# Last stage of a three-layer transformer program: the second block's last products by column halves, and the work behind them reordered

### Which function is being tuned?

```python
def second_block(x, ...):
    for l in range(DEPTH_2):
        ...
        x = x + merged @ w_out[l]
        h2 = _rmsnorm(x, norm_mlp[l])
        x = x + jnp.square(jax.nn.relu(h2 @ w_ff1[l])) @ w_ff2[l]
    return _rmsnorm(x, norm_final)

def _rmsnorm(x, g):
    x32 = x.astype(jnp.float32)
    y = x32 * lax.rsqrt(jnp.mean(x32 * x32, axis=-1, keepdims=True) + EPS)
    return (y * g.astype(jnp.float32)).astype(x.dtype)
```

### What was edited?

TensorE makes block 1's last twelve products (512 columns each) as twelve of columns 0 to 255 of the panel and twelve of columns 256 to 511, the latter into a second bank of PSUM (tile `n00`), with a semaphore behind each half. VectorE takes block 1 in two pieces: the first addition still covers all 512 columns of the panel's bank (whose upper half holds the sum up to the weight half before), the second adds the other bank's 256 columns. ScalarE squares three pieces instead of two. VectorE, no longer GpSimd, adds up the sums of squares; GpSimd takes only the power, and scales columns 0 to 383 of block 0. VectorE scales columns 384 to 1023 of both blocks, both at its end; ScalarE scales columns 0 to 383 of block 1 and stores them itself, while SyncE stores the other three pieces.

```diff
+LAST_SPLIT = 384
+        ss_parts = st(252, 4)
...
             (SyncE)
+            results = out.rearrange("(b p) d -> b p d", p=P)
+            sp.wait_ge(first_rows_high, 1)
+            sp.dma_start(results[0][:, 0:LAST_SPLIT], tok[:, 0, 0:LAST_SPLIT]).then_inc(stored, 16)
             for b in range(NB):
-                for c, ready in enumerate((result_high, result_ready)):
-                    cs = slice(c * 512, (c + 1) * 512)
-                    sp.wait_ge(ready, b + 1)
-                    sp.dma_start(out.rearrange("(b p) d -> b p d", p=P)[b][:, cs], tok[:, b, cs]).then_inc(stored, 16)
+                cs = slice(LAST_SPLIT, D)
+                sp.wait_ge(result_ready, b + 1)
+                sp.dma_start(results[b][:, cs], tok[:, b, cs]).then_inc(stored, 16)
...
             (TensorE, low_weights)
-                                             stop=(i == len(halves) - 1 and k == 3))
+                                             stop=(i == len(halves) - 1 - (by_block and b == 1) and k == 3))
...
             (TensorE, last weight half)
                         wait_parts(part, half)
-                        for b in range(NB):
+                        second, _ = tile_for(part, "n00")
+                        for b, cs, to, ended in ((0, slice(0, 512), ps[:, 0, :], first_block_done), (1, slice(0, 256), ps[:, 1, 0:256], done),
+                                                 (1, slice(256, 512), second[:, 0:256], last_half_done)):
+                            own = cs.start > 0
                             for k in range(4):
                                 high, low = (t[:, 4 * i + k, b * P:(b + 1) * P] for t in of)
-                                pe.matmul(ps[:, b, 0:width], high, hi[:, k, :], start=False, stop=False)
-                                pe.matmul(ps[:, b, 0:width], high, lo[:, k, :], start=False, stop=False)
-                                mm = pe.matmul(ps[:, b, 0:width], low, hi[:, k, :], start=False, stop=(k == 3))
-                            mm.then_inc(done if b else first_block_done, 1)
+                                pe.matmul(to, high, hi[:, k, cs], start=(own and k == 0), stop=False, skip_group_check=cs.stop == 256)
+                                pe.matmul(to, high, lo[:, k, cs], start=False, stop=False, skip_group_check=cs.stop == 256)
+                                mm = pe.matmul(to, low, hi[:, k, cs], start=False, stop=(k == 3), skip_group_check=cs.stop == 256)
+                            mm.then_inc(ended, 1)
...
             (ScalarE)
-            for b in range(NB):
-                act.wait_ge(last_columns, b + 1)
-                act.wait_ge(squares, 4 * LAYERS + 4 + b)
-                act.activation(unused, x[:, b, 512:D], ACT.Square, scale=D ** -0.5, accum_out=ss_last[:, b:b + 1]).then_inc(squares, 1)
-                act.wait_ge(last_root, b + 1)
-                act.activation(tok[:, b, 0:512], tok[:, b, 0:512], ACT.Identity, scale=rstd[:, b:b + 1]).then_inc(result_high, 1)
+            pieces = ((0, 512, 1024), (1, 512, 768), (1, 768, 1024))
+            for n, (b, s, e) in enumerate(pieces):
+                act.wait_ge(last_columns, n + 1)
+                if n:
+                    act.wait_ge(last_squares, n)
+                act.activation(unused[:, 0:e - s], x[:, b, s:e], ACT.Square, scale=D ** -0.5, accum_out=ss_parts[:, n:n + 1])\
+                   .then_inc(last_squares, 1)
+            act.wait_ge(last_root, 2)
+            act.activation(tok[:, 1, 0:LAST_SPLIT], tok[:, 1, 0:LAST_SPLIT], ACT.Identity, scale=rstd[:, 1:2]).then_inc(result_high, 1)
+            act.wait_ge(result_high, 1)
+            act.dma_start(out.rearrange("(b p) d -> b p d", p=P)[1][:, 0:LAST_SPLIT], tok[:, 1, 0:LAST_SPLIT]).then_inc(stored, 16)
...
             (VectorE, finish)
+                v.wait_ge(squares, 4 * LAYERS + 4)
+                v.tensor_scalar(ss, ss, 1.0, EPS, ALU.mult, ALU.add)
                 v.drain()
                 buffer = panel[last.turn("panel", "down1")[0]]
-                for b in range(NB):
-                    if b == 0:
-                        v.wait_ge(first_block_done, 1)
-                    else:
-                        panel_of(v, last, "down1")
-                    v.scalar_tensor_tensor(x[:, b, 512:D], buffer[:, b, :], rstd_sq[:, b:b + 1], x[:, b, 512:D], ALU.mult, ALU.add)
-                    v.drain().then_inc(last_columns, 1)
-                    v.tensor_tensor(tok[:, b, 512:D], x[:, b, 512:D], gain[:, 512:D], ALU.mult)
-                    v.drain()
-                for b in range(NB):
+
+                def last_piece(b, s, e, of, to):
+
+                    v.scalar_tensor_tensor(x[:, b, s:to], of, rstd_sq[:, b:b + 1], x[:, b, s:to], ALU.mult, ALU.add)
+                    v.drain().then_inc(last_columns, 1)
+                    v.tensor_tensor(tok[:, b, s:e], x[:, b, s:e], gain[:, s:e], ALU.mult)
+                    v.drain()
+
+                def last_sums(b, piece):
+
+                    v.wait_ge(last_squares, piece + 1)
+                    if b:
+                        v.tensor_scalar(ss_last[:, b:b + 1], ss_parts[:, piece:piece + 1], ss[:, b:b + 1], ss_parts[:, 1:2], ALU.add, ALU.add)
+                    else:
+                        v.tensor_scalar(ss_last[:, b:b + 1], ss_parts[:, piece:piece + 1], ss[:, b:b + 1], None, ALU.add)
+                    v.drain().then_inc(last_sum, 1)
+
+                def last_rows(b):
+
                     v.wait_ge(last_root, b + 1)
-                    v.tensor_scalar(tok[:, b, 512:D], tok[:, b, 512:D], rstd[:, b:b + 1], None, ALU.mult).then_inc(result_ready, 1)
+                    v.tensor_scalar(tok[:, b, LAST_SPLIT:D], tok[:, b, LAST_SPLIT:D], rstd[:, b:b + 1], None, ALU.mult).then_inc(result_ready, 1)
+
+                v.wait_ge(first_block_done, 1)
+                last_piece(0, 512, 1024, buffer[:, 0, :], 1024)
+                last_sums(0, 0)
+                panel_of(v, last, "down1")
+                last_piece(1, 512, 768, buffer[:, 1, :], 1024)
+                v.wait_ge(last_half_done, 1)
+                last_piece(1, 768, 1024, tile[last.turn("tile", "n00")[0]][:, 0:256], 1024)
+                last_sums(1, 2)
+                last_rows(0)
+                last_rows(1)
...
             (GpSimd)
-            g.wait_ge(squares, 4 * LAYERS + 4)
-            g.tensor_scalar(ss, ss, 1.0, EPS, ALU.mult, ALU.add)
-            g.drain()
             for b in range(NB):
-                at = slice(b, b + 1)
-                g.wait_ge(squares, 4 * LAYERS + 4 + b + 1)
-                g.tensor_tensor(ss_last[:, at], ss_last[:, at], ss[:, at], ALU.add)
-                g.drain()
-                g.tensor_tensor(rstd[:, at], ss_last[:, at], half_power[:, 0:1], ALU.pow).then_inc(last_root, 1)
+                g.wait_ge(last_sum, b + 1)
+                g.tensor_tensor(rstd[:, b:b + 1], ss_last[:, b:b + 1], half_power[:, 0:1], ALU.pow).then_inc(last_root, 1)
+                if b == 0:
+                    g.wait_ge(last_root, 1)
+                    first_rows = tok[:, 0, 0:LAST_SPLIT]
+                    g.tensor_tensor(first_rows, first_rows, rstd[:, 0:1].broadcast_to([P, LAST_SPLIT]), ALU.mult).then_inc(first_rows_high, 1)
```

More of the change, by code:

```diff
@@ L525, in block_kernel @@
         first_block_done = sem("first_block_of_last_panel_done")
+        last_half_done = sem("second_half_of_second_block_done")
         last_columns = sem("last_columns_of_result_ready")
+        last_squares = sem("squares_of_last_columns_ready")
+        last_sum = sem("sum_of_last_squares_ready")
         last_root = sem("last_row_rstd_ready")
+        first_rows_high = sem("first_columns_of_first_rows_ready")
         result_high = sem("first_half_of_result_ready")
```

### What does the profiler show before the change?

One profiled execution on the slowest core, in us unless ns is written; L12 is line 12 of the kernel. 1 busy time (PEld: TensorE's weight loads), 2 busy tenths in 40 slices (PEclk: granted clock), 3 DMA queues, 4 the chain that ended last, 5 costly groups with the idle time before them and its releaser, 6 DMA issues.

```text
span 1157.1 us, 15957 instructions
## 1 busy us (share of the span) xinstructions
PE 1141.3 (99%) x6207; PEld 950.2 (82%) x6207; DVE 823.7 (71%) x1245; ACT 586.4 (51%) x736; POOL 137.2 (12%) x152
## 2 busy tenths in 40 slices
PE   7999999999999999999999999999999999999997
PEld 6888777787998777878888888998777878888886
DVE  5565656666689899787777454599899787777443
ACT  6445565644436666633555333525776534555332
POOL 1222231100003143000000000003234000000000
PEclk9999999999999999999999999999999999999999
DMA  9545543457545668654555555545677654655640
GB/s 362 193 171 206 194 186 121 175 185 275 171 153 201 208 182 223 195 183 163 184 190 197 212 188 188 177 152 216 187 213 220 182 182 146 218 183 186 217 161 37
DMA packets 35323, 219.34 MB, mean 190 GB/s; under 512 B 3888, under 2 KB 5680, under 8 KB 10928
## 3 DMA queue, kind: packets, MB, share of 16 engines
q1 hardware_dynamic: 32800, 204.67, 50.6%
q0 software_dynamic: 1728, 12.58, 5.8%
q10 hardware_dynamic: 720, 1.06, 0.3%
HBM read 217.25 MB, written 1.05 MB: 189 GB/s over the span
## 4 chain that ended last, share of the span: by engine, by line
PE 81%; issue 15%; DVE 1%; ACT 1%; DVEq 1%; DMA 1%; POOL 0%; POOLq 0%; ACTq 0%
PE panel L921 35%; PE panel L925 17%; PE panel L992 5%; PE tile L1006 4%; PE panel L995 3%; PE panel L969 3%; PE panel L968 3%; PE panel L967 3%; PE heads_out L1346 1%; PE heads_out L1200 1%; PE tile L1260 1%; PE tile L1369 1%; PE tile L1366 1%; DMA area<-in_x_columns_dram 1%; DVEq L2058 1%
## 5 line engine op out<-in xcount | busy, mean ns | idle before, releaser
L630 DVE TENSOR_TENSOR ring_parts<-ring,ring_parts 128x2048 fp32r<-128x2048 f32 (+2 forms) x172 | 389.8, 2271 | 161.5 <-ACT ring_parts L596 155.6
L596 ACT ACTIVATE ring_parts<-ring 128x2048 fp32r<-128x2048 f32 (+2 forms) x184 | 346.8, 1888 | 255.1 <-PE panel L925 203.8
L921 PE MATMUL panel<-ring_parts,hT 128*128 128x512 f32 (+2 forms) x1344 | 329.2, 392 | 4.0 <-issue 2.7
L921 PEld LDWEIGHTS panel<-ring_parts,hT 128*128 128x128 f32 x1344 | 241.2, 189 | 60.3 <-issue 12.7
L921 PE MATMUL panel<-ring_parts,area_parts 128*128 128x512 f32 x736 | 178.5, 391 | 0.0
L925 PE MATMUL panel<-ring_parts,hT 128*128 128x512 f32 (+2 forms) x672 | 170.4, 388 | 0.0
L921 PEld LDWEIGHTS panel<-ring_parts,area_parts 128*128 128x128 f32 x736 | 138.1, 188 | 29.5
L925 PEld LDWEIGHTS panel<-ring_parts,hT 128*128 128x128 f32 x672 | 121.2, 188 | 25.5 <-issue 2.5
L992 PE MATMUL panel<-hT,ring_parts 128*128 128x512 f32 x512 | 129.9, 393 | 0.0
L2205 DVE SCALAR_TENSOR_TENSOR area<-area,cw 128x256 f32<-128x256 f32 x240 | 104.7, 497 | 2.9
L992 PEld LDWEIGHTS panel<-hT,ring_parts 128*128 128x128 f32 x512 | 91.6, 189 | 16.0
(11 more groups left out here) (248 smaller groups left out, 1133.0 us busy)
## 6 DMA issues: line engine op xcount, KB each, us to landing
ring<-in_w_layers_dram SPq DMA_DIRECT2D x140, 1024.0 KB, 4.9
ring<-in_w_first_dram SPq DMA_DIRECT2D x38, 1024.0 KB, 5.0
ring_parts<-in_w_layers_dram POOLq DMA_DIRECT2D x12, 1024.0 KB, 8.7
ring<-in_w_first_dram SPq DMA_DIRECT2D x5, 512.0 KB, 10.1
area<-in_second_bias_dram SPq DMA_DIRECT2D x8, 320.0 KB, 3.2
ring<-in_w_layers_dram SPq DMA_DIRECT2D x4, 560.0 KB, 4.0
area<-in_first_bias_dram SPq DMA_DIRECT2D x4, 384.0 KB, 4.4
area<-in_later_bias_dram SPq DMA_DIRECT2D x1, 1536.0 KB, 12.2
```

What stands on the lines that cost most here:

```text
L596: act.activation(ring_lo[:, SLOTS + hi, 0:w], ring[:, slot, 0:w], ACT.Copy).then_inc(high_ready, 1)
L630: g.tensor_tensor(ring_lo[:, slot, 0:w], ring[:, slot, 0:w], ring_lo[:, SLOTS + hi, 0:w], ALU.subtract).then_inc(low_ready, 1)
L921: pe.matmul(ps[:, b, 0:width], t[:, 4 * i + k, b * P:(b + 1) * P], hi[:, k, :], start=(i == k == 0 and t is of[0]), stop=False)
```

### How fast was the old version?

| | before |
|---|---|
| median of 3 runs (lowest to highest) | 1159.21 us (1157.47 to 1159.25) |
| the profiled execution's own time | 1158.94 us |
| its span | 1157.1 us |
| TensorE (PE) busy | 1141.3 us, 99% of the span |
| VectorE (DVE) busy | 823.7 us, 71% |
| ScalarE (ACT) busy | 586.4 us, 51% |
| GpSimd (POOL) busy | 137.2 us, 12% |
| granted TensorE clock, mean | 0.996 |
| the four stores of the result | 256 KB each, median 2.0 us from issue to landing |

### What happened to the run time?

The edit hardly moved the run time (+0.16%).

| | before | after |
|---|---|---|
| median of 21 runs (lowest to highest) | 1157.91 us (1157.33 to 1159.73) | 1160.47 us (1158.87 to 1161.45) |
| the profiled execution's own time, its span | 1158.94, 1157.1 us | 1159.13, 1157.3 us |
| tail: start of block 0's addition on VectorE to the end of the span | 1148.01 to 1157.1: 9.09 us | 1146.56 to 1157.3: 10.74 us |

The ratio is 1.0016, with a 95% interval from 1.0009 to 1.0022: the changed kernel is about 1.9 us slower, within the 0.2% that was called no change, but not on the side of the forecast, and 1160.47 us lies outside the range.

What follows compares the result with a forecast made beforehand. TensorE, busy 99%, was taken as the bound, the change acting only behind its last products. A result at 1153.7 instead of 1154.02 us, plus 0.1 to 0.3 from stores, made a 0.3 to 0.6 us gain: 1158.7 us, between 1157.2 and 1159.9.

Steps and rivals of the forecast that it cites:

- The last products end 0.16 us later: Block 1's last products on TensorE: twenty-four of 256 columns take 2.88 us for 2.71, ending near 1150.85 instead of 1150.69.
- VectorE is free for the last half just behind the products, near 1151.1: After block 0's work, a full-width addition of 0.75 us and a gain product, VectorE can add block 1's last 256 columns.
- GpSimd's product: GpSimd's scaling of block 0's 384 columns should take about 0.75 us and end before the second root is wanted.
- Sum and handovers 0.3 us: Between the last square with its accumulator and block 1's root, which would start near 1152.5 instead of 1152.68 us.
- The last stores return 0.1 to 0.3 us: At the program's end, stores leaving from two queues may return this much, though block 0's larger store leaves just ahead.
- 0.2% is hardly to be had: From last product to end takes 6.4 us, 3.1 of it the store, so a gain of 2.3 us is unlikely.
- the slowdown by crowding and a stretched product: At the end, VectorE stretches GpSimd's product, the second root waits and stores crowd: 2.5 us, giving 1161.7; slower had chance 0.04.

Runs made afterwards that it cites:

- the seventh: The changed kernel with the column split undone and block 0's columns 384 to 1023 scaled early on ScalarE: ratio 1.0004 to the kernel before, tail 9.61 us.
- the two with padding: 30 idle instructions more on VectorE, 20 on GpSimd: in the changed kernel 1.0009, with split undone and early store 0.9994, against the kernel before.

### Why was the prediction wrong?

The measured outcome: 0.16% slower by the ratio, about 1.9 us. The medians, 1160.47 us for 1157.91, lie further apart; at an equal mean clock of TensorE (0.999 or more) it took 1159.24 us for 1157.6. The forecast was 0.3 to 0.6 us faster, counted from 1159.21 us, the median of three executions, which 21 put at 1157.91; so what tells against it is the direction, more than the distance from 1158.7 us.

The main cause of the slowdown is the loading of instructions, 0.91 us, for which the prediction had no term. The change lengthened VectorE's program from 1726 to 1735 recorded instructions and shortened GpSimd's from 203 to 198, and so a boundary of VectorE's instruction loading came to lie in front of the last gain product, and an 8 KB transfer of instructions amid the last stores. With 30 idle instructions more on VectorE and 20 on GpSimd, and nothing else changed, the tail (from block 0's addition to the end) fell from 10.74 to 9.83 us; it was 9.09 before the change. That idle instructions take this much away is measured; that what they move is the loading of instructions is read from where the standstills lie and from the instruction transfers that moved with them. The rest is the column split (0.63 us) and a store that leaves too late (0.22 us); these two were undone together. Alone they gave about as much: with the products whole again the root of block 1 came 0.93 us earlier, some 0.36 of it the standstill, which then lay behind it; with block 0's columns 384 to 1023 stored early the stores took 0.23 us less. The sum: 9.09, less 0.11 by which the tail is shorter with all three out of the way, plus 0.63, 0.22 and 0.91, is 10.74. Each term comes from single profiles, good to about 0.1 us.

- **"The last products end 0.16 us later": right.** They came 0.12 us apart and ended 0.15 us later.
- **"VectorE is free for the last half just behind the products, near 1151.1": the step that failed first.** Counted from block 0's addition that was 3.1 us; it took 3.8. The prediction had counted the sum for block 0 ahead of block 1's first addition and that addition's full 0.75 us, and both came nearly so (the addition began 1.97 us behind block 0's, for 1.9). What it had wrong is the gain product of 256 columns behind them: it began 0.2 us later and took 0.85 us instead of about 0.4, while GpSimd scaled 384 columns; with GpSimd idle, a product of the same size took 0.43. All four kernels with the split show the 0.85; no run took GpSimd's scaling away alone. The prediction had thought of VectorE stretching GpSimd's work, and not of the other direction; GpSimd's product took 0.83 us where 0.75 was expected. So VectorE came to the second half 0.95 us after it was complete. With the instruction loading out of the way in both, the last scaling ended 6.51 us after block 0's addition with the split, and 5.88 with the products whole again (and block 0's columns 384 to 1023 scaled early on ScalarE): 0.63 us.
- The Trainium skill, GPSIMD Engine Reference, section "Key points", says that GpSimd shares its SBUF interfaces with VectorE and that VectorE instructions with two SBUF inputs contend. The trace agrees: the product of two SBUF operands took 0.85 us instead of 0.43, while, with the products whole again, the addition with an operand in PSUM kept its 0.75 us beside the same scaling.
- **"Sum and handovers 0.3 us" behind the square: 0.78.** VectorE had to end the last gain product first, and it began that one 0.47 us late, with no wait that the profile shows ("issue"). In all the traces VectorE stands still for 0.44 to 0.47 us in front of its 1216th recorded instruction, without a wait that the profile shows, and as long in front of the 1472nd, where the profile puts it down to TensorE. In front of the 1728th it does so in every kernel that has one, but for one in which it waits there for the root. Before the change the program had 1726. In the kernel with the idle instructions the standstill sat among those, and the last scaling ended 0.36 us earlier.
- The Trainium skill, Runtime: NRT & Kernel Launch, section "Instruction fetch mechanics", says that an engine's instructions are refilled in blocks of 256, and that the cost of crossing a boundary is mostly hidden. The distance agrees with the trace, 256 instructions from one of these places to the next; the cost was not hidden at the end of this program, where a crossing showed 0.44 to 0.47 us on VectorE and, before the change, 0.47 on GpSimd. At VectorE's 960th instruction, 256 ahead of the 1216th, operations follow each other without a gap.
- **"The last stores return 0.1 to 0.3 us": 0.79 lost.** Of it 0.55 went with the 8 KB transfer of instructions that took 0.62 us amid the last stores; one of the 16 transfer engines landed about half a microsecond behind the others, and the program ends with the last landing. Both were gone with the longer programs (stores 3.32 us instead of 3.87). A transfer then appeared at 987 us, behind GpSimd's standstill among its idle instructions, and the other one 0.6 us behind VectorE's standstill. That leaves GpSimd for the late one, whose 197th instruction after the change lies right behind its last root; this is argued, since GpSimd and VectorE were not lengthened one at a time, and that the late engine is the one that carried the transfer is not shown directly. Another 0.22 us are the crowding that the prediction named and left without a price (its own 0.1 to 0.3 us of return came from no row): block 0's 320 KB now left just ahead of the last two stores (3.32 against 3.10 us with them early).
- ScalarE's own queue was not the cause: with that store issued by SyncE instead, the tail was 10.82 us.
- **"0.2% is hardly to be had": right in size, and it cut both ways.** The whole tail is 9 us; the slowdown by crowding and a stretched product that was priced at 2.5 us came as 1.65, mostly by another mechanism.

That the profiled spans are level (1157.1 and 1157.3 us) says nothing of the change: the execution profiled after it had a mean granted clock of 1.00 instead of 0.97 in the first 100 us and had block 0 complete 1.45 us earlier.

### What carries over to other kernels?

Splitting the last piece pays only if the engine behind it is free when the halves are ready: lay out that engine's whole queue in time first, with the operations of the neighbour that slow it down. In a tail of a few microseconds compare timelines from the last common event, and look at "issue" gaps and at instruction transfers among the stores: a change of a few instructions moves both. A kernel that loses half a microsecond for no visible reason can be tried with idle instructions added in a stretch where the engine waits anyway.

### What did the runs show of the hardware that was not expected?

VectorE stood still for 0.44 to 0.47 us in front of its 1216th, 1472nd and 1728th recorded instruction, 256 apart (not at the 960th, where its operations follow each other without a gap), and the place is fixed by the number of instructions ahead of it: in six of the seven changed kernels it was in front of the 1728th (in the seventh the engine waits for the root there). The 8 KB transfers of instructions near the end took 0.3 to 0.7 us each, and in all five changed kernels without padding the last landing came 0.44 to 0.66 us behind the one before it of the same store; in the two with padding the 16 landings lay within 0.16 us.
